# Modulation sums as fp32 products on TensorE, weight quarter ahead of x, first values chunk in the opening

## The chip, the cores and the metric

The kernel runs on all 8 cores of one Trainium2 chip, every core the same program on its own share of the query rows. The metric is the device time of the slowest core in microseconds (us), the median of several runs. TensorE is called PE here, VectorE DVE, ScalarE ACT, GpSimd POOL and SyncE SP, as in the profile.

## What is computed

One residual block over 2048 positions of width 1024 (reference, cut):

```python
ada = silu(c) @ w_ada + b_ada            # c: one row of 1024; w_ada: 1024 x 3072
shift, scale, gate = split(ada, 3)
h = layernorm(x) * (1 + scale) + shift
proj = h @ w_in                          # 4104 columns: q, k, v, gate of 4 heads A and 8 heads B, and 8 forget logits
ya = diff_attention(...)                 # 4 heads, softmax of two maps, p0 - lam * p1
yb = forgetting_attention(...)           # 8 heads, bias from running sums of log_sigmoid(forget logits)
y = concat([ya * silu(ag), yb * silu(bg)]) @ w_out
x = layernorm(alpha * x + gate * y) * ln_g + ln_b
```

## The kernel before

Each core normalises all 2048 rows of x and projects keys and values for all of them, but queries and outputs only for its own 256. Heads are worked in 8 groups (4 of kind A, 4 pairs of kind B). x is cut into 4 chunks of 512 rows (`ch`), the width into 8 steps of 128 (`k`). fp32 operands of the projections are split into a high and a low part (`h_hi`, `h_lo`, `w_hi`, `w_lo`), so one step of a projection is three matmuls of 512 columns. A projection is called by kind and group: K (keys), Q, V (values), G (gates); K(0) and V(0) below are those of group 0.

**The opening** comes ahead of the first scores. A tile `t` is a pair (ch, k), and `tile_at` gives the order. For each tile PE transposes four 128 x 128 squares of normalised x into a ring of three banks (`transpose_x`, L1397); ACT modulates it into `modulated` (L728) and for tiles 0 to 13 writes the high part (`top`, L732); DVE writes the high part of the others (L974); POOL writes the low part (L650); and PE multiplies the tile with the key weights of group 0 (`key_products`, L1490). A transpose of tile t waits for the high part of tile t-3. PE issues transposes three tiles ahead (`AHEAD`). Each half chunk `forget_logits` (L1507) adds eight small fp32 matmuls, four at a time beside each other in 32-column strips (eight entries of the trace a call). Chunks 0 and 1 (`PAIRED`, 16 tiles) are interleaved by quarters of the width, since shift and scale come in quarters (`PIECES`, two steps k each); then chunks 2 and 3 follow, eight tiles each.

The statistics of a chunk are eight `bn_stats` on DVE (L942), an aggregate (L950), Ln and Exp on ACT (L709, L711), a Newton step on DVE (L957 to L961), and the normalisation itself shared by DVE (L968) and ACT (L797). All engines are in-order and the order on each is written out by hand.

**Shift and scale.** `w_ada` comes in four quarters of 8 transfers (k) of 256 KB. DVE multiplies and adds them up, 32 instructions (`sum_piece`, L1008 to L1021); the shift columns of the first quarter are summed by PE (`shift_step`, L1411). Then `modulation_columns` (L1418) sums over the partitions with small matmuls, and DVE adds the bias (`modulation`, L1023).

**SP's queue** issues all loads in one order: columns, chunk 0 of x, constants, chunk 1, weight block 0, the four quarters of `w_ada` (with a small transfer behind the first), chunk 2, selectors, block 1, chunk 3 behind the last sum. **Weight blocks** (K, Q, V, G of a group) have three raw and low slots and two high slots (`hi_slot`).

**Behind the opening** each group runs one fixed PE order: V of chunks 0 to 3 with the scores among them, G, K of the next group, Q, and the values products `values` (L1601). In group 0 the running sums of the forget logits (`running_sums`, L1543) stand behind K(1) chunk 0, and `decay_columns` on DVE (L1133) behind `mix_maps` (L1219).

Of the kernel before, what the change touches and what calls it, by code (L numbers as in the profile page):

```python
# [22 lines left out]
P = 128  # L23
# [74 lines left out]
def projection_jobs():  # L98
    jobs = []
    for ch in range(NC):  # L100
        jobs.append(("K", 0, ch))
    jobs.append(("Q", 0, 0))
    for g in range(GROUPS - 1):
        jobs += [("V", g, ch) for ch in range(NC)] + [("G", g, 0)]
        jobs += [("K", g + 1, ch) for ch in range(NC - 1)] + [("Q", g + 1, 0), ("K", g + 1, NC - 1)]

    return jobs + [("V", GROUPS - 1, 0), ("G", GROUPS - 1, 0)] + [("V", GROUPS - 1, ch) for ch in range(1, NC)]


def misc_uses():  # L110
    uses = [("ZT", 0, pair) for pair in range(NC // 2)]
    for g in range(GROUPS):
        uses.append(("VT", g, 0))
# [31 lines left out]
def hi_slot(b):  # L145
# [7 lines left out]
    if g == 0:  # L153
        return 0 if kind == "V" else 1
# [26 lines left out]
def build(nc, x, x_own, columns, early_cols, w_blocks, w_out, rel_bias, w_ada, w_gate, ln_g, ln_b, consts,  # L181
          selectors, out, gate_scratch):
    ctx = ExitStack()
    with ctx:
# [29 lines left out]
        v_t = sb("v_t", [P, 2, CH])  # L214
        y_t = sb("y_t", [P, GROUPS, NQ])
# [5 lines left out]
        with ExitStack() as early:  # L221
# [4 lines left out]
            rel_diag = early.enter_context(nc.sbuf_tensor("rel_diag", [P, SEL * A_HEADS], F32))  # L226
        scores = sb("scores", [P, NTT // 2, 2, FOLD])
# [44 lines left out]
        ada_acc = sem("ada_acc")  # L272
# [111 lines left out]
        def norm_on_dve(ch, j):  # L384
            return j < (TPC // 2, 0, TPC // 2, 1)[ch]
# [7 lines left out]
        shift_row = k_t[0:1, 0:PK * P]  # L393
# [3 lines left out]
        IN_PIECE, PAIRED = 2 * PK, 2 * KT  # L397
# [34 lines left out]

        AHEAD = 3
# [18 lines left out]

        def w_lo_on_dve(b):

            return b > 0 and (b % 2 == 0 or b == 1)
# [80 lines left out]
        def _(sp):  # L536
# [12 lines left out]
            load_x(0)  # L549
            sp.dma_start(consts_sb[:, :], consts).then_inc(consts_in, 16)  # L550
# [32 lines left out]
            for b in range(2, 7):  # L583
# [48 lines left out]
        def _(pool):  # L632
            pool.memset(rel_diag[:, :], 0.0).then_inc(rel_zero, 1)
# [4 lines left out]
            def split_lo(b):  # L638

                for part in range(2):  # L640
                    ks = w_part(part)
                    pool.wait_ge(w_hi_done, 2 * b + part + 1)
                    pool.tensor_tensor(w_lo[:, b % 3, ks], w_raw[:, b % 3, ks], w_hi[:, hi_slot(b), ks].bitcast(F32), ALU.subtract).then_inc(w_ready_p, 1)  # L643
# [8 lines left out]
            pool.wait_ge(norm_ready, 2)  # L652
# [5 lines left out]
            for t in range(NC * KT):  # L658
                if not lo_on_dve(t):
# [41 lines left out]
        def _(act):  # L701
# [11 lines left out]
            def split_hi(b):  # L713
# [4 lines left out]
                for part in range(2):  # L718
                    act.activation(w_hi[:, hi_slot(b), w_part(part)], w_raw[:, b % 3, w_part(part)], ACT.Copy).then_inc(w_hi_done, 1)  # L719
# [81 lines left out]
            inverse_deviation(1)  # L801
            split_hi(0)
            normalize(1, range(TPC - 1))
            act.wait_ge(ada_rows, 1)
            act.activation(shift_row, misc[0:1, 0:PK * P], ACT.Copy).then_inc(ada_copied, 1)
            normalize(1, range(TPC - 1, TPC))
            for t in range(PAIRED):
                if t % IN_PIECE == 0:
                    act.wait_ge(mod_ready, 2 * (t // IN_PIECE + 1))
# [979 lines left out]
```

## Time and profile before

| | us |
|---|---|
| median of 3 runs | 628.94 (628.31 to 629.34) |
| profiled execution | 630.1 |
| its span on the slowest core (core 3) | 628.2 |
| spans of the 8 cores | 624.4 to 628.2 |
| busy PE / DVE / ACT / POOL | 586.0 / 397.2 / 241.7 / 193.0 |

The span runs from the first to the last instruction of a core. A row of the timeline gives the start, the duration, the engine, the line and operation, the tiles written and read, the count, and in brackets how long the engine sat idle before it and what ended that. Ends of matmuls are modelled, so rows of PE overlap a little. The granted clock is given as a share of 2.4 GHz.

### The profile page before, as it was taken

Reading aid. Unit: us, or ns where it says so; the run is one execution under the profiler, and the core shown is the slowest. Engines: PE = TensorE matmul, PEld = TensorE weight load, DVE = VectorE, ACT = ScalarE, POOL = GpSimd, SP = SyncE. Lnnn points to the kernel's source line nnn. Section 1 sums busy time; section 2 is a strip of 40 time slices with the busy share of each in tenths; the row PEclk is TensorE's granted clock in tenths of the full one; section 3 lists DMA queues with packets and bytes.
Section 4 is the critical chain, followed back from the end, with each engine's and each line's share of the span. In section 5 each row is a group of like instructions: output and inputs, shape, how many; then the busy total and the mean of one; then the engine's idle time right before and its main releaser. Section 6 shows DMA issues by size and latency. Waiting matters only on the chain.

```text
span 628.2 us, 9729 instructions; the slowest of 8 cores (624.4 to 628.2 us)
## 1 busy us (share of the span) xinstructions
PE 586.0 (93%) x3482; PEld 475.2 (76%) x3482; DVE 397.2 (63%) x964; ACT 241.7 (38%) x574; POOL 193.0 (31%) x205
## 2 busy tenths in 40 slices
PE   0579799999999999999999999999999999999994
PEld 0256566888878887888788878887888788878773
DVE  3887855478748865786578757615651565145867
ACT  0666754260235114511343155314540454045800
POOL 0157373071016301540136012600270028013830
PEclk9969989999999999999999999999999999999998
DMA  7999202020202111120203020201020202015701
GB/s 219 325 300 298 83 2 67 1 84 2 83 2 74 44 54 49 47 72 18 85 17 101 18 69 0 68 1 69 0 68 1 68 2 68 0 34 181 256 1 67
DMA packets 22864, 47.11 MB, mean 75 GB/s; under 512 B 2336, under 2 KB 6688, under 8 KB 22816
## 3 DMA queue, kind: packets, MB, share of 16 engines
q1 hardware_dynamic: 22816, 46.48, 23.3%
q8 instruction: 28, 0.46, 0.3%
q14 instruction: 20, 0.16, 0.1%
HBM read 45.42 MB, written 1.05 MB: 74 GB/s over the span
## 4 chain that ended last, share of the span: by engine, by line
PE 84%; SPq 4%; POOL 4%; DVE 3%; DMA 2%; ACT 2%; issue 1%; DVEq 0%; POOLq 0%
PE proj L1472 20%; PE proj L1474 19%; PE proj L1473 19%; PE st L1566 6%; PE po L1614 3%; SPq L554 2%; PE misc L1598 2%; DMA w_ada_sb<-in_w_ada 2%; PE po L1620 2%; PE st L1405 2%; POOL acc_den L680 1%; POOL late_hi_r L685 1%; PE proj L1501 1%; PE po L1591 1%; PE proj L1503 1%
## 5 line engine op out<-in xcount | busy, mean ns | idle before, releaser
L1472 PE MATMUL proj<-h_hi,w_hi 128*128 128x512 f32 (+1 forms) x608 | 241.6, 397 | 0.0
L1474 PE MATMUL proj<-h_hi,w_lo 128*128 128x512 f32 (+1 forms) x608 | 224.6, 369 | 0.0
L1473 PE MATMUL proj<-h_lo,w_hi 128*128 128x512 f32 (+1 forms) x608 | 224.5, 369 | 0.0
L1472 PEld LDWEIGHTS proj<-h_hi,w_hi 128*128 128x128 f32 x608 | 114.6, 188 | 21.7 <-issue 5.5
L1474 PEld LDWEIGHTS proj<-h_hi,w_lo 128*128 128x128 f32 x608 | 114.5, 188 | 20.1
L1473 PEld LDWEIGHTS proj<-h_lo,w_hi 128*128 128x128 f32 x608 | 114.9, 189 | 14.9 <-issue 0.7
L643 POOL TENSOR_TENSOR w_lo<-w_raw,w_hi 128x512 fp32r<-128x512 f32 x32 | 40.4, 1285 | 254.5 <-ACT w_hi L719 229.7
L680 POOL TENSOR_TENSOR acc_den<-scores,acc_den 128x448 f32<-128x448 f32 (+6 forms) x104 | 83.5, 802 | 14.9
L741 ACT ACTIVATE k_t<-proj 128x512 f32<-128x512 f32 x32 | 19.1, 596 | 145.2 <-PE proj L1474 141.5
L1152 DVE TENSOR_TENSOR st<-st,table 128x32 f32<-128x32 f32 (+1 forms) x128 | 26.5, 207 | 53.2 <-PE st L1566 52.9
L987 DVE TENSOR_TENSOR w_lo<-w_raw,w_hi 128x512 fp32r<-128x512 f32 x32 | 26.7, 875 | 47.9 <-ACT w_hi L719 47.9
L1180 DVE TENSOR_TENSOR scores<-scores,po 128x512 f32<-128x512 f32 (+15 forms) x128 | 46.4, 428 | 13.5 <-PE po L1591 13.5
L782 ACT ACTIVATE scores<-scores 128x512 f32<-128x512 f32 (+15 forms) x128 | 44.6, 421 | 18.5 <-DVE scores L1180 17.6
L777 ACT ACTIVATE scores<-st,decay 128x256 f32<-128x256 f32 (+15 forms) x128 | 35.9, 394 | 35.7 <-DVE acc_max L1166 35.7
L1566 PEld LDWEIGHTS st<-q_t,k_t 64*128 64x128 f32 x512 | 36.3, 187 | 11.0 <-issue 7.8
L1566 PE MATMUL st<-q_t,k_t 64*128 64x160 f32 (+15 forms) x512 | 43.8, 310 | 0.7 <-ACT scores L777 0.7
L773 ACT ACTIVATE scores<-st 128x512 f32<-128x512 f32 (+7 forms) x64 | 20.7, 408 | 46.1 <-DVE acc_max L1159 46.1
L1166 DVE SCALAR_TENSOR_TENSOR acc_max<-st,decay,acc_max 128x240 f32<-128x240 f32 (+14 forms) x120 | 36.7, 347 | 2.4 <-DVE st L1152 0.2
L719 ACT ACTIVATE w_hi<-w_raw 128x512 fp32r<-128x512 f32 x64 | 36.7, 627 | 2.9 <-DMA w_raw<-in_w_blocks 2.8
L1405 PE MATMUL st<-consts_sb,early_hi 128*128 128x128 f32 x64 | 12.0, 331 | 22.0 <-ACT early_hi L797 20.1
L671 POOL COPY acc_den<-scores 128x32 f32<-128x32 f32 x8 | 1.7, 210 | 95.5 <-ACT scores L782 95.5
L1159 DVE TENSOR_TENSOR acc_max<-st,acc_max 128x480 f32<-128x480 f32 (+14 forms) x60 | 25.5, 425 | 5.8 <-DVE st L1152 0.4
(212 smaller groups left out, 781.9 us busy)
## 6 DMA issues: line engine op xcount, KB each, us to landing
w_raw<-in_w_blocks SPq DMA_DIRECT2D x32, 512.0 KB, 4.0
w_ada_sb<-in_w_ada SPq DMA_DIRECT2D x32, 256.0 KB, 12.0
early_hi<-in_x SPq DMA_DIRECT2D x8, 512.0 KB, 11.8
y_t<-in_w_gate SPq DMA_DIRECT2D x16, 256.0 KB, 3.2
late_lo<-in_x SPq DMA_DIRECT2D x4, 512.0 KB, 9.5
late_hi<-in_w_out SPq DMA_DIRECT2D x4, 512.0 KB, 6.5
late_lo<-in_w_out SPq DMA_DIRECT2D x4, 512.0 KB, 7.9
y_t<-in_x SPq DMA_DIRECT2D x2, 512.0 KB, 11.8
```

What stands on the lines that cost most here:

```text
L643: pool.tensor_tensor(w_lo[:, b % 3, ks], w_raw[:, b % 3, ks], w_hi[:, hi_slot(b), ks].bitcast(F32), ALU.subtract).then_inc(w_ready_p, 1)
L680: pool.tensor_tensor(part, score_tile(t), part, ALU.add).then_inc(den_step, 1)
L719: act.activation(w_hi[:, hi_slot(b), w_part(part)], w_raw[:, b % 3, w_part(part)], ACT.Copy).then_inc(w_hi_done, 1)
L777: act.activation(dst[:, m, :], src[:, m, :], ACT.Identity, bias=decay[:, t, head:head + 1]).then_inc(s_out, 1)
L782: act.activation(score_tile(t), score_tile(t), ACT.Exp).then_inc(prob_ready, 1)
L987: dve.tensor_tensor(w_lo[:, b % 3, ks], w_raw[:, b % 3, ks], w_hi[:, hi_slot(b), ks].bitcast(F32), ALU.subtract).then_inc(w_ready_d, 1)
L1166: ins = dve.scalar_tensor_tensor(far[:, m, :], part[:, m, :], col, far[:, m, :], ALU.add, ALU.max)
L1180: dve.tensor_tensor(score_tile(t), score_tile(t), by_map(po)[:, :, OWN * t:NQ], ALU.subtract).then_inc(sub_done, 1)
L1472: pe.matmul(out_ap, w_hi[:, hi_slot(b), k, :], hi, start=(k == 0), stop=False)
L1473: pe.matmul(out_ap, w_hi[:, hi_slot(b), k, :], lo, start=False, stop=False)
L1474: ins = pe.matmul(out_ap, w_lo[:, b % 3, k, :], hi, start=False, stop=(k == KT - 1))
L1566: ins = pe.matmul(dst[:, m, :], k_t[rows, t * P:(t + 1) * P], q_t[rows, OWN * t:NQ], start=True, stop=True)
```

## The change

The parts are these. (1) The 32 sums on DVE and `shift_step` go. `modulation_rows(q)` on PE multiplies a quarter of `w_ada` (8 steps) by SiLU(c), which stands in the first column of 32-column weights that are zero otherwise (`silu_pad`), four steps beside each other in four strips; DVE copies the 512 columns out (`take_rows`), and `modulation_columns` sums over the partitions, strips included. (2) SP loads the first quarter of `w_ada` ahead of chunk 0, and block 0 and the second quarter ahead of chunk 1. (3) Tiles run as chunk 0 k 0 to 3, chunk 1 k 0 to 3, then quarters of both. (4) V(0) of chunk 0 is projected in two steps at each of the tiles k 0 to 3 of chunk 2, from a third high slot (`first_v`), whose split stands ahead of chunk 2 on ACT and POOL. (5) Group 0 is put in another order, without that projection.

```diff
     def norm_on_dve(ch, j):
-        return j < (TPC // 2, 0, TPC // 2, 1)[ch]
+        return j < (TPC // 2, TPC // 2, TPC // 2, 1)[ch]
-    tile_at = [(ch, k) for q in range(PIECES) for ch in range(2) for k in range(q * PK, (q + 1) * PK)]
+    tile_at = [(ch, k) for ch in range(2) for k in range(2 * PK)]
+    tile_at += [(ch, k) for q in range(2, PIECES) for ch in range(2) for k in range(q * PK, (q + 1) * PK)]
...
# SP
-        load_x(0)
-        sp.dma_start(consts_sb[:, :], consts).then_inc(consts_in, 16)
-        load_x(1)
-        load_block(0)
-        load_ada(0)
-        sp.dma_start(early_sb[:, :], early_cols).then_inc(early_in, 16)
-        for q in range(1, PIECES):
+        load_ada(0)
+        load_x(0)
+        sp.dma_start(consts_sb[:, :], consts).then_inc(consts_in, 16)
+        load_block(0)
+        load_ada(1)
+        sp.dma_start(early_sb[:, :], early_cols).then_inc(early_in, 16)
+        load_x(1)
+        for q in range(2, PIECES):
             load_ada(q)
         load_x(2)
+        load_block(2)
...
-        load_block(1)
-        sp.wait_ge(ada_rows, 1)
-        sp.wait_ge(ada_acc, PIECES * KT)
-        load_x(3)
+        sp.wait_ge(ada_rows, PIECES)
+        load_x(3)
+        load_block(1)
...
# POOL
-        pool.wait_ge(norm_ready, 2)
+        pool.wait_ge(norm_ready, 1)
         split_lo(0)
...
         for t in range(NC * KT):
+            if t == PAIRED:
+                pool.wait_ge(norm_ready, 3)
+                split_lo(2)
...
# ACT
+            if t == first_of_piece[1] + PK:
+                inverse_deviation(1)
+                normalize(1, range(TPC))
...
         inverse_deviation(2)
+        take_k(0, 0)
+        split_hi(2)
         normalize(2, range(TPC))
-        take_k(0, 0)
+        take_k(0, 1)
...
# DVE
+        def take_rows(q):
+            dve.wait_ge(ada_rows, q + 1)
+            dve.tensor_copy(piece_sum(q), po[:, :]).then_inc(ada_copied, 1)
...
         for ch in range(2):
+            take_rows(ch)
+            modulation(ch)
             for n in range(2 * TPC):
                 half_stats(ch, n)
             statistics(ch)
...
-        for n in range(2, PIECES * KT):
-            sum_piece(n)
...
+        for q in range(2, PIECES):
+            take_rows(q)
+            modulation(q)
+        for n in range(2 * TPC):
             half_stats(2, n)
...
# PE
+        def modulation_rows(q):
+            if q:
+                pe.wait_ge(ada_copied, q)
+            for half in range(KT // LANES):
+                for i in range(LANES):
+                    k, rows = half * LANES + i, slice(i * LANE, (i + 1) * LANE)
+                    pe.wait_ge(ada_in[q * KT + k], 16)
+                    ins = pe.matmul(po[rows, :], silu_pad[:, k, :], w_ada_sb[:, q, k, :], start=(half == 0), stop=(half == 1))
+            ins.then_inc(ada_rows, 1)
...
+        modulation_rows(0)
+        modulation_columns(0)
+        pe.wait_ge(consts_in, 16)
+        for t in range(AHEAD):
             transpose_x(t)
+        modulation_rows(1)
...
-        columns_at = {1: 1, IN_PIECE + 1: 2, 2 * IN_PIECE + 1: 3}
+        rows_at, columns_at = {4: 2, 7: 3}, {2: 1, 6: 2, 9: 3}
+        next_chunk = tile_at.index((1, 0))
...
+            if t == next_chunk:
+                for u in range(next_chunk, next_chunk + AHEAD):
+                    transpose_x(u)
+            if t in rows_at:
+                modulation_rows(rows_at[t])
...
+            if ch == 2 and k < KT // 2:
+                project("V", 0, 0, steps=range(2 * k, 2 * k + 2))
+            if ch == 3 and k == 1:
+                turn_v(0, 0)
             key_products(t)
-            if k % LANES == LANES - 1:
+            if (ch, k) == (NC - 1, KT - 2):
+                forget_logits(ch, 0)
+            if k % LANES == LANES - 1 and (ch, k) != (NC - 1, LANES - 1):
                 forget_logits(ch, k // LANES)
...
+            if g == 0:
+                project("K", 1, 0)
+                project("K", 1, 1, between=lambda k: running_sums() if k == 2 else None)
+                spread_sum(0)
+                project("K", 1, 2)
+                project("Q", 1)
+                project("K", 1, 3, between=two_values)
```

On DVE and ACT, group 0 changes with it: the split of block K(1) stands ahead of the maxima's subtraction, and `silu_gate(0)`, `take_running_sums` and `decay_columns` stand ahead of `mix_maps(0)`.

## Rows read from the trace of the kernel before

**Rows 1.** PE's timeline of core 3, single rows of opening and group 0

```profile
20.11 1.94 PE L1405 MATMUL st<-consts_sb,early_hi 128*128 128x128 f32 x8 [20.11 <-ACT early_hi L797]
...
37.83 1.84 PE L1427 MATMUL st<-ones,k_t 128*128 128x1 f32 x8 [2.58 <-DVE k_t L1020]
...
47.97 0.48 PE L1501 MATMUL proj<-h_hi,w_hi 128*128 128x512 f32 x1
...
50.24 0.48 PE L1501 MATMUL proj<-h_hi,w_hi 128*128 128x512 f32 x1
...
54.44 0.95 PE L1427 MATMUL st<-ones,k_t 128*128 128x1 f32 x8
...
55.64 0.48 PE L1501 MATMUL proj<-h_hi,w_hi 128*128 128x512 f32 x1
...
56.77 0.48 PE L1501 MATMUL proj<-h_hi,w_hi 128*128 128x512 f32 x1
...
63.89 1.85 PE L1445 MATMUL po<-rel_diag,sel_sb 128*128 128x16 f32 x16
66.16 1.50 PE L1405 MATMUL st<-consts_sb,early_hi 128*128 128x128 f32 x12 [0.42 <-issue]
...
99.67 0.39 PE L1472 MATMUL proj<-h_hi,w_hi 128*128 128x256 f32 x1
...
106.49 0.39 PE L1472 MATMUL proj<-h_hi,w_hi 128*128 128x512 f32 x1
...
107.17 0.39 PE L1472 MATMUL proj<-h_hi,w_hi 128*128 128x512 f32 x1
```

**Rows 2.** The chain that ended last, core 3: start, duration, what

```profile
79.27 1.87 PE st L1515 x8
...
87.07 0.99 PE st L1515 x8
...
104.00 1.77 PE st L1566 x16
```

**Rows 3.** DVE's timeline of the opening, core 3

```profile
12.90 2.50 DVE L942 BATCH_NORM_STATS2 stats<-early_hi 128x6 f32<-128x512 f32 x4 [2.36 <-DMA early_hi<-in_x]
...
36.94 0.75 DVE L1020 SCALAR_TENSOR_TENSOR k_t<-w_ada_sb,silu_c,po 128x512 f32<-128x512 f32 x1 [0.49 <-DMA w_ada_sb<-in_w_ada]
...
51.32 0.75 DVE L1020 SCALAR_TENSOR_TENSOR k_t<-w_ada_sb,silu_c,po 128x512 f32<-128x512 f32 x1
...
59.25 0.43 DVE L950 BATCH_NORM_AGGREGATE mean_var<-stats 128x2 f32<-128x12 f32 x4
...
75.41 0.81 DVE L974 TENSOR_SCALAR h_hi<-st,scale,shift 128x512 fp32r<-128x512 f32 x1
```

**Rows 4.** Windows of core 3: length, PE busy, granted clock, DMA share, GB/s

```profile
20.00:21.00 1.00, 0.90 (x5) 1.00 0.79 283
...
36.00:37.00 1.00, 0.00 (x0) 0.50 0.91 254
...
45.00:46.00 1.00, 1.00 (x8) 0.91 1.06 348
```

**Rows 5.** Transposes, early on core 0 and late on core 3: ns min/median/max

```profile
L1405 PE MATMUL st<-consts_sb,early_hi x8: 421/421/448, 19.0 to 20.5; 128*128 128x128 f32 x8
...
L1405 PE MATMUL st<-consts_sb,late_lo x32: 270/272/329, 83.5 to 94.1; 128*128 128x128 f32 x32
```

**Rows 6.** Who waited for whom on PE, 64 to 104 us: total, times, longest

```profile
PE proj L1501 <- POOL h_lo L650: 3.3, 5, 1.3
PE st L1405 <- DVE h_hi L974: 1.3, 1, 1.3
```

**Rows 7.** DVE's timeline of group 0, core 3

```profile
141.82 0.37 DVE L1126 SCALAR_TENSOR_TENSOR y_t<-work 128x128 f32<-128x128 f32 x1
...
168.20 0.42 DVE L1210 TENSOR_TENSOR work<-po,work 128x256 f32<-128x256 f32 x1 [1.74 <-PE po L1614]
```

**Rows 8.** POOL's timeline of group 0, core 3

```profile
129.57 12.47 POOL L680 TENSOR_TENSOR acc_den<-scores,acc_den 128x448 f32<-128x448 f32 x14
```

More of the change, by code:

```diff
@@ L99, in projection_jobs @@
     jobs = []
-    for ch in range(NC):
-        jobs.append(("K", 0, ch))
-    jobs.append(("Q", 0, 0))
+    jobs += [("K", 0, 0), ("K", 0, 1), ("V", 0, 0), ("K", 0, 2), ("K", 0, 3), ("Q", 0, 0)]
     for g in range(GROUPS - 1):
-        jobs += [("V", g, ch) for ch in range(NC)] + [("G", g, 0)]
+        jobs += [("V", g, ch) for ch in range(0 if g else 1, NC)] + [("G", g, 0)]
         jobs += [("K", g + 1, ch) for ch in range(NC - 1)] + [("Q", g + 1, 0), ("K", g + 1, NC - 1)]
@@ L110, in misc_uses @@
 def misc_uses():
-    uses = [("ZT", 0, pair) for pair in range(NC // 2)]
+    uses = [("ZT", 0, 0), ("VT", 0, 0), ("ZT", 0, 1)]
     for g in range(GROUPS):
-        uses.append(("VT", g, 0))
+        if g:
+            uses.append(("VT", g, 0))
         if 1 <= g <= A_HEADS:
@@ L451, in h_split, with split_rank @@
             return h_ready_d if mine else h_ready_p, sum(lo_on_dve(u) == mine for u in range(t + 1))
+        def split_rank(b):
+            return (0, 2, 1)[b] if b < 3 else b
         def w_lo_on_dve(b):
-            return b > 0 and (b % 2 == 0 or b == 1)
+            return b > 0 and b != 2 and (b % 2 == 0 or b == 1)
         def w_split(b, part):
@@ L581, in load_gate @@
                 sp.dma_start(gate_w, w_gate[k, :, half * CH:(half + 1) * CH]).then_inc(gate_w_in, 16)
-            for b in range(2, 7):
+            for b in range(3, 7):
                 load_block(b)
@@ L718, in split_hi @@
                 for part in range(2):
-                    act.activation(w_hi[:, hi_slot(b), w_part(part)], w_raw[:, b % 3, w_part(part)], ACT.Copy).then_inc(w_hi_done, 1)
+                    act.activation(hi_of(b)[:, w_part(part)], w_raw[:, b % 3, w_part(part)], ACT.Copy).then_inc(w_hi_done, 1)
             def modulate(t):
@@ L833, in _ @@
             take_z(1)
-            split_hi(2)
             take_q(0)
@@ L1099, in _ @@
                     take_z(0)
+                if ch == 3 and k == 3:
+                    take_v(0, 0)
             split_w_lo(1)
@@ L1457, in take_misc, with project @@
                 return misc
-            def project(kind, g, ch=0, before=None, between=None):
+            def project(kind, g, ch=0, before=None, between=None, steps=range(KT)):
                 n, b = job(kind, g, ch), block_of(kind, g)
-                dst = take_bank(n)
+                dst = take_bank(n) if 0 in steps else proj[n % 2]
                 whole = kind in "KV"
                 out_ap = dst[:, :] if whole else dst[:, 0:NQ].rearrange("p (t j) -> p t j", j=OWN)
-                for k in range(KT):
+                for k in steps:
                     if before:
@@ L1652, in _ @@
             for g in range(GROUPS - 1):
+                ahead = 0 if g else 1
                 if g:
@@ L1655, in _ @@
                 else:
-                    project("V", g, 0, between=lambda k: score_step(g, k))
-                project("V", g, 1, before=lambda k: score_step(g, KT + k))
-                turn_v(g, 0)
+                    project("V", g, 1, between=lambda k: score_step(g, k))
+                project("V", g, 1 + ahead, before=lambda k: score_step(g, KT + k))
+                turn_v(g, ahead)
                 def maxima(k):
@@ L1666, in maxima @@
                         spread_max(g)
-                project("V", g, 2, between=maxima)
-                turn_v(g, 1)
-                project("V", g, 3, between=lambda k: turn_v(g, 2) if k == 4 else None)
+                project("V", g, 2 + ahead, between=maxima)
+                turn_v(g, 1 + ahead)
+                if g:
+                    project("V", g, 3, between=lambda k: turn_v(g, 2) if k == 4 else None)
                 project("G", g, between=lambda k: turn_v(g, 3) if k == 5 else None)
```

156 lines of the change are left out of this document (66 added, 90 removed).

## The prediction

> **What bounds the kernel now.** Over the whole span PE is the busy engine (586.0 us of 628.2, DVE 397.2), so I first asked where PE isn't busy. The slices of the page put almost all of its idle time ahead of 100 us; from the first scores on (104.00, [rows 2]) PE's timeline has no gap of a microsecond before the last group. So the time of the core is the end of the opening plus a nearly fixed stretch of PE work: 628.2 - 104.0 = 524.2 us. The other cores have the same remainder and start their scores up to 3.8 us sooner, which is the spread of the spans. The change can act in two ways only: it moves the start of the scores, and it takes PE work out of the remainder.
>
> Then I read the opening on PE's timeline. The first transposes start at 20.11, which is 4.7 us behind the end of the statistics of chunk 0 (12.90 + 2.50 = 15.40) [rows 1, 3]. PE then stops and goes, with one K product done, until it waits for the second quarter's sum and goes on at 37.83; that quarter's last transfer lands at about 36.9 [rows 1, 3]. From 37.83 PE is busy without a real gap to 65.7, the first 7.3 us of it at the low clock: the granted clock is 0.50 in the window at 36 and 0.91 in that at 45 [rows 4]. Transposes of chunk 2 (tile 16) start at 66.16, Q(0) starts at 99.67 [rows 1]. Between these two PE has stalls behind DVE and POOL [rows 6] and a second low stretch (a call of forget logits takes 1.87 us at 79.27, 0.99 at 87.07 [rows 2]).
>
> **Unit prices.** One tile in the steady stretch, transposes and three products, is 56.77 - 55.64 = 1.13 us. With a call of forget logits it is 50.24 - 47.97 = 2.27, so a call adds 1.14. One step of a projection is (107.17 - 106.49) = 0.68 us, and a chunk of V is 8 steps, 5.5 us. Eight column sums take 0.95 us at the high clock and 1.84 at the low one [rows 1]. `modulation_rows` is not in the trace, but it has the form of two calls of forget logits (32-column fp32 weights, 512 columns, four strips): 2 x 0.99 plus one change of form, 2.1 us, and at the low clock 2 x 1.87 = 3.7 [rows 2]. Bounds: 2.0 to 3.9. Eight fp32 matmuls one behind the other would be up to four times that; I exclude it, since the strips of the same form overlap in the trace.
>
> **Part 1 and 2, sums and loads: when does PE start in earnest?** The 32 sums of DVE (0.75 each, [rows 3]) leave, but the last ends at 52.1 [rows 3] beside a PE that is full, so by themselves they are worth nothing on the path. What counts is the new order. Landing goes by bytes: 2.1 MB are in at 12.9 and 9.25 MB at 36.9 [rows 3], that is 3.36 us per MB. In the new order the first quarter is in at 13, chunk 0 (4.24 MB) at 20, the second quarter (7.0 MB) at 29.4, chunk 1 (9.27 MB) at 37.
> - The first rows follow their transfers (14); a copy of 512 columns, taken like one sum of that size, 0.75; columns 1.84; bias, estimated, 0.3: 17. DVE waits for that ahead of the statistics of chunk 0. Those end at the later of 17 + 5.0 and 20 + 2, about 22.3. Transposes 4.7 later: 27.0. Before it was 20.1: chunk 0 pays 6.9 us for the quarter ahead of it.
> - Three tiles of transposes at the low clock, 1.94/2 each [rows 1]: 29.9. `modulation_rows(1)`, whose data is in: 3.7, to 33.6. Tile 3's transposes, products of tiles 0 and 1, columns of the second quarter: 0.5 + 1.4 + 0.95, to 36.4. Bias 0.3.
> - Here is the added wait that matters: DVE runs `take_rows(1)` and `modulation(1)` ahead of the statistics of chunk 1. Behind that wait stand eight `bn_stats` (5.0 us; 4 take 2.50, [rows 3]) and then 4.7 us to the first transposes: 36.7 + 5.0 + 4.7 = 46.4. ACT stands behind it too, at tile 4. PE meanwhile does tiles 2 and 3 and one forget call and is idle from about 42.
> - From 46.4 PE has work without a gap, as before from 37.83. The stretch from there to the end of the fourth columns (54.44 + 0.95 = 55.4) took 17.6 us. The new one lacks the products of tiles 1 to 3 (2.0), a forget call (1.14) and one set of columns (0.95), and has two more `modulation_rows` (4.2): the same 17.6, low stretch included. So the fourth columns end at 64.0, 8.6 us later.
>
> The low clock of this start is read from durations: transposes take 421 ns at 19 us and 272 late in the opening [rows 5], though the granted clock stands at 1.00 in the window at 20 [rows 4]; I go by the durations. The Trainium skill, "TensorE: Matmul & The Clock Gate", Part 1, says that the throttled state is the default and activity releases it, and by that rule the durations are right and the column is only unset so early. By the column the early transposes and rows would take some 3 us less, of which the landing of the second quarter gives back one, and the result would be 627.8; it is in the range either way.
>
> **Part 3, from there to chunk 2.** DVE starts the statistics of chunk 2 only behind `modulation(3)`: 0.3 + 5.0 + 0.43, then as before from the end of the aggregate (59.68) to tile 16's transposes (66.16) 6.5: 12.2 us, so 76.2. PE's own work in it is 4 x 1.13 + 3 x 0.68 + 1.14 + 1.85 = 9.6, so it idles 2.6 us. Before it was 55.4 to 66.16, 10.8. Tile 16 is 10.0 us late. Chunk 3's load waits for the fourth rows (about 60) and lands by 69, well ahead of its statistics. Block 2 lands by 60, and its splits on ACT and POOL lie in the time in which DVE makes the statistics and PE waits; without that cover they would cost up to the time that POOL needs for two halves.
>
> **Part 4, V(0) of chunk 0 in chunk 2.** From tile 16 to Q(0) took 33.5 us. The work in it at the high clock is 3 x 0.45 (transposes of a tile are 1.13 - 0.68) + 13 x 1.13 + 3 x 0.68 + 5 x 1.14 + 0.45 (`turn_z`) = 24.2; 9.3 are stalls and low clock (the waits list 4.6 of it [rows 6], less than the gaps between starts, as ends are modelled). With V (5.5) and its turning (0.45) in it PE has 30.2 us of its own. DVE had the high part of the fourth tile ready 10.1 us behind tile 16's first transposes (75.41 + 0.81 [rows 3]) and PE now needs 10.2 to get there, so PE binds; the moved forget call also fills the wait ahead of the last tile. I take 30.2, with nothing stalled; the other bound is 33.5 + 5.95. Q(0) at 106.4 against 99.7: 6.8 us later.
>
> **Part 5, group 0.** It loses the same 5.5 + 0.45 = 5.95 us of PE. Does something else end last there? The log of the forget gates was ready 38.2 us behind the scores' start (142.2) [rows 7]; PE now wants it at 38.7 - 5.5 + 2.0 = 35.2. DVE's and ACT's part of it no longer waits behind a V chunk and the split of K(1), some 2 to 4 us, so the stall is 0 to 1.2; I take 0. POOL's sums end at 142.0 [rows 8], 38.0 behind the start, and PE wants them at 38.7 in both orders. DVE waited 1.74 for the values products at 168.2 [rows 7]; its chain now ends some 8 us behind the mixing and still ahead of PE by 2 to 3. So all 5.95 are saved.
>
> **Sum.** 6.8 - 5.95 = +0.85 us. Span 629.1; the profiled execution lies 1.9 above its span (630.1 against 628.2) and 1.2 above the median of the runs, so the median is 628.94 + 0.85 = 629.8.
>
> **Rivals.**
> - *The start is better than the worst case* (0.25). If chunk 0 lands 1 us sooner and PE's low stretch behind 46 is short or absent (its cost before: half of 7.3, 3.6 us), the sum is 1 + 3.3 lower: 625.5. For it: the cores differ by 3.8 us in just this. Against: PE is idle for some 4 us ahead of the start, as before.
> - *The whole saving arrives* (0.10). If DVE free of its sums lets the opening end where it did, at 99.7, only -5.95 is left: 623.0. For it: V fills stalls. Against: the two waits of DVE behind PE's columns, above.
> - *A new low stretch* (0.20), slower than before. The 2.6 us of idle time ahead of tile 16, behind waits for DVE's late high parts of tiles 14 and 15, could lower the clock for chunk 2 as the stalls before 76 us did: 2.4 to 3.6 us of loss in a stretch that is now full of work, 633. It decides if the granted clock falls to 0.50 behind 70 us.
> - *V doesn't hide* (0.05). If DVE and POOL still pace chunk 2 and V comes on top, Q(0) is up to 3 us later still: also 633.
> - The forecast itself 0.40, with 627.6 to 632 as its own range (T of chunk 1 at 45 to 48, unit prices, 0 to 1.2 us in group 0).
>
> **Range and chances.** 623.5 to 634.5 leaves out about a half of the second rival and the tails. A measurement of this kernel tells about 0.2%, 1.26 us, from no change. Faster: 0.25 + 0.10 + 0.02 of the forecast's own; within: 0.20; slower: 0.18 + 0.25.
>
> **What would show it.** In the changed profile: first transposes of chunk 0 near 27, those of chunk 1 near 46 with PE idle ahead of them, the fourth columns' end near 64, chunk 2's transposes near 76, Q(0) near 106, no wait for POOL in the K products of chunk 2, and 518 us from the first scores to the end. I am wrong if chunk 1's statistics start well ahead of 36, if `modulation_rows` takes more than 4 us, if the clock differs from 7 us low behind 46, or if group 0 has a new wait of PE at the running sums.

## The result and the profile after

The changed kernel takes 630.39 us (median of 20 runs, 629.82 to 631.47), the kernel before, run beside it on the same chip, 628.74 us. Three slow executions of the kernel before, at 640.71 to 690.64 us, are left out of the ratio, which is 1.0029, interval 1.0022 to 1.0037: slower by 1.8 us. The profiled execution took 629.82 us, its longest span is 628.0 us (core 4). The forecast was 629.8.

The page of the changed kernel: span, busy time of each engine, granted clock in 40 slices, and the chain that ended last by engine.

```profile
span 628.0 us, 9776 instructions; the slowest of 8 cores (625.8 to 628.0 us)
PE 594.8 (95%) x3532; PEld 476.2 (76%) x3532; DVE 381.2 (61%) x937; ACT 239.8 (38%) x571; POOL 196.4 (31%) x208
PEclk9579899999999999999999999999999999999998
PE 90%; DVE 5%; DMA 2%; ACT 1%; issue 1%; POOL 0%; SPq 0%; DVEq 0%; ACTq 0%; POOLq 0%
```

PE is busy 8.8 us longer than before and DVE 16.0 us less: the sums have changed engine. They pay for it in the opening. PE's timeline of core 4, with the rows that answer to [rows 1]:

```profile
14.26 1.02 PE L1439 MATMUL st<-ones,k_t 128*128 128x1 f32 x8 [0.87 <-DVE k_t L1034]
25.00 2.79 PE L1418 MATMUL st<-consts_sb,early_hi 128*128 128x128 f32 x12 [9.72 <-ACT early_hi L811]
27.73 3.06 PE L1431 MATMUL po<-w_ada_sb,silu_pad 128*32 128x512 f32 x16
...
32.60 0.95 PE L1439 MATMUL st<-ones,k_t 128*128 128x1 f32 x8
...
43.16 0.41 PE L1418 MATMUL st<-consts_sb,y_t 128*128 128x128 f32 x2 [2.16 <-issue]
...
45.37 2.77 PE L1431 MATMUL po<-w_ada_sb,silu_pad 128*32 128x512 f32 x16
...
52.47 1.92 PE L1431 MATMUL po<-w_ada_sb,silu_pad 128*32 128x512 f32 x16
...
57.80 0.95 PE L1439 MATMUL st<-ones,k_t 128*128 128x1 f32 x8
...
70.62 2.44 PE L1418 MATMUL st<-consts_sb,early_hi 128*128 128x128 f32 x12 [0.40 <-DVE early_hi L988]
...
104.76 0.39 PE L1483 MATMUL proj<-h_hi,w_hi 128*128 128x256 f32 x1
...
109.03 1.30 PE L1596 MATMUL st<-q_t,k_t 64*128 64x256 f32 x10
```

The first transposes start at 25.00 (20.11 before), tile 16's at 70.62 (66.16), Q(0) at 104.76 (99.67). A `modulation_rows` takes 3.06, 2.77 and 1.92 us; the following windows of the same core say why it isn't one price (length, PE busy, granted clock, DMA share, GB/s):

```profile
26.00:28.00 2.00, 2.00 (x13) 0.50 1.06 368
...
30.00:32.00 2.00, 2.00 (x16) 0.99 0.97 299
44.00:46.00 2.00, 2.00 (x11) 0.50 1.08 362
...
72.00:74.00 2.00, 2.00 (x13) 0.50 0.00 0
```

The first two calls (27.73 and 45.37) run partly at the low level (0.50, that is 1.2 GHz), the last (52.47) wholly at the high one. The fourth window is new as a stretch: on five of the eight cores chunk 2 now begins at the low clock, behind PE's idle time ahead of tile 16.

DVE is where the waits for the sums show. Rows of its timeline on core 4:

```profile
15.46 4.84 DVE L962 BATCH_NORM_STATS2 stats<-early_hi 128x6 f32<-128x512 f32 x8
...
33.58 0.16 DVE L1041 TENSOR_TENSOR shift<-st,columns_sb 128x2 f32<-128x2 f32 x1 [1.97 <-PE st L1439]
...
33.73 2.46 DVE L962 BATCH_NORM_STATS2 stats<-y_t 128x6 f32<-128x512 f32 x4
...
48.28 0.69 DVE L1034 COPY k_t<-po 128x512 f32<-128x512 f32 x1 [6.18 <-PE po L1431]
51.38 0.16 DVE L1041 TENSOR_TENSOR shift<-st,columns_sb 128x2 f32<-128x2 f32 x1 [2.40 <-PE st L1439]
...
54.46 0.69 DVE L1034 COPY k_t<-po 128x512 f32<-128x512 f32 x1 [2.85 <-PE po L1431]
58.79 0.16 DVE L1041 TENSOR_TENSOR shift<-st,columns_sb 128x2 f32<-128x2 f32 x1 [3.64 <-PE st L1439]
...
58.93 4.84 DVE L962 BATCH_NORM_STATS2 stats<-early_hi 128x6 f32<-128x512 f32 x8
```

Before, DVE summed each transfer as it landed, beside PE ([rows 3]); now it idles 6.18, 2.40, 2.85 and 3.64 us, behind PE, which comes to a quarter's sums only when its queue does.

**All cores, not one.** In the execution profiled before, core 3 began its scores 1.1 us behind the next one and 2.7 us behind the median of the cores; in that of the changed kernel seven of eight begin within 1.1 us of each other. So the slowest cores hide part of the loss. The table has the medians of the eight cores of each profiled execution: start of tile 16's transposes, start of the first scores, and from there to the first scores of group 1; the time is the ratio to the kernel before.

| kernel | time | tile 16 | first scores | tile 16 to scores | group 0 |
|---|---|---|---|---|---|
| before | 1 | 64.6 | 101.3 | 37.0 | 64.1 |
| changed | 1.0029 | 70.6 | 108.9 | 38.2 | 58.4 |
| V part alone | 0.9912 | 64.8 | 102.7 | 37.8 | 58.4 |
| sums and loads alone | 1.0101 | 70.5 | 106.7 | 36.3 | 64.1 |

108.9 - 101.3 = +7.6, group 0 gives 5.65 back (64.07 to 58.42), about +2.0 is left, and the runs show +1.8. The rest of the document uses these columns.

### The profile page after: what moved, and what is told of

It is laid out like the page before. It is cut to its first block, busy times and chain, and to the rows that moved or that the text cites. A ratio compares the mean times of both kernels' runs of the same rounds, so it can differ in the third digit from the quotient of the medians.

```text
span 628.0 us, 9776 instructions; the slowest of 8 cores (625.8 to 628.0 us)
## 1 busy us (share of the span) xinstructions
PE 594.8 (95%) x3532; PEld 476.2 (76%) x3532; DVE 381.2 (61%) x937; ACT 239.8 (38%) x571; POOL 196.4 (31%) x208
## 4 chain that ended last, share of the span: by engine, by line
PE 90%; DVE 5%; DMA 2%; ACT 1%; issue 1%; POOL 0%; SPq 0%; DVEq 0%; ACTq 0%; POOLq 0%
PE proj L1483 21%; PE proj L1485 20%; PE proj L1484 20%; PE st L1596 6%; PE po L1643 3%; PE po L1637 3%; PE st L1418 2%; PE misc L1503 2%; DVE stats L962 2%; PE po L1431 2%; DMA w_ada_sb<-in_w_ada 1%; PE po L1621 1%; PE proj L1520 1%; PE proj L1737 1%; PE st L1534 1%
## 5 line engine op out<-in xcount | busy, mean ns | idle before, releaser
L1483 PE MATMUL proj<-h_hi,w_hi 128*128 128x512 f32 (+1 forms) x576 | 228.0, 396 | 0.0
L1484 PE MATMUL proj<-h_lo,w_hi 128*128 128x512 f32 (+1 forms) x576 | 212.3, 369 | 0.0
L1483 PEld LDWEIGHTS proj<-h_hi,w_hi 128*128 128x128 f32 x576 | 108.7, 189 | 20.6 <-issue 5.3
L1484 PEld LDWEIGHTS proj<-h_lo,w_hi 128*128 128x128 f32 x576 | 109.0, 189 | 14.5 <-issue 1.0
L694 POOL TENSOR_TENSOR acc_den<-scores,acc_den 128x448 f32<-128x448 f32 (+6 forms) x104 | 81.9, 787 | 14.9
L755 ACT ACTIVATE k_t<-proj 128x512 f32<-128x512 f32 x32 | 19.1, 597 | 144.5 <-PE proj L1485 140.4
L1194 DVE TENSOR_TENSOR scores<-scores,po 128x512 f32<-128x512 f32 (+15 forms) x128 | 46.4, 430 | 12.3 <-PE po L1621 12.3
L1007 DVE TENSOR_TENSOR w_lo<-w_raw,w_hi 128x512 fp32r<-128x512 f32 x30 | 25.1, 876 | 43.3 <-ACT w_hi L733 43.3
L1596 PEld LDWEIGHTS st<-q_t,k_t 64*128 64x128 f32 x512 | 36.3, 187 | 10.8 <-issue 7.8
L1637 PEld LDWEIGHTS po<-scores,v 128*128 128x128 f32 x128 | 23.3, 188 | 5.0
## 6 DMA issues: line engine op xcount, KB each, us to landing
early_hi<-in_x SPq DMA_DIRECT2D x8, 512.0 KB, 11.9
y_t<-in_x SPq DMA_DIRECT2D x2, 512.0 KB, 12.2
```

The source lines that it names most:

```text
L694: pool.tensor_tensor(part, score_tile(t), part, ALU.add).then_inc(den_step, 1)
L1194: dve.tensor_tensor(score_tile(t), score_tile(t), by_map(po)[:, :, OWN * t:NQ], ALU.subtract).then_inc(sub_done, 1)
L1483: pe.matmul(out_ap, hi_of(b)[:, k, :], hi, start=(k == 0), stop=False)
L1484: pe.matmul(out_ap, hi_of(b)[:, k, :], lo, start=False, stop=False)
L1596: ins = pe.matmul(dst[:, m, :], k_t[rows, t * P:(t + 1) * P], q_t[rows, OWN * t:NQ], start=True, stop=True)
L1637: ins = pe.matmul(po[:, OWN * t:NQ], v[:, t, :], score_tile(t)[:, 0, :], start=(t == 0), stop=(t == NTT - 1))
```

## Experiments

All are compared with the kernel before, run beside them. Where two experiments are compared, the two ratios are, or milestones that are medians over the eight cores of one execution each.

**1. The V part alone.** The kernel before, plus:

```diff
+                if ch == 2 and k < KT // 2:
+                    project("V", 0, 0, steps=range(2 * k, 2 * k + 2))
+                if ch == 3 and k == 1:
+                    turn_v(0, 0)
```

with `first_v`, its load and split ahead of chunk 2, the moved forget call, and the new order of group 0. The sums are those of before, fp32 on DVE; nothing in this kernel is in bf16.

> The kernel before with only the second half of the change: V(0) of chunk 0 projected within chunk 2, the unneeded K, Q and V heads of group 0 put in their new order; modulation sums in bf16 pieces and the old load order as they were. Theory A (the opening and group 0 are two separate accounts): the eight V products fall partly into PE's waits for GpSimd's h_lo tiles in chunk 2, the stretch from tile 16 to Q(0) grows from 33.5 by 0 to 1.5 us, and group 0 from its first scores to scores(1) shrinks from 64.1 to about 58.7, so 623 to 625 us. Rival B (the work is only moved): the opening grows by what group 0 loses, 628 to 629 us. Rival C (ScalarE's copy of v_t waits for turn_z(0) and holds back modulate 22 and 23): tile 16 to Q(0) grows by 1.5 to 2.5 us, 625 to 626.

Measured: 624.26 us, ratio 0.9912 (0.9898 to 0.9925). Tile 16 is where it was; from there to the scores 37.8 against 37.0, group 0 58.4 against 64.1. Theory A holds: 5.95 us of PE work put into chunk 2 cost 0.8 us there. Windows of core 4 from tile 16 to Q(0), the kernel before first (length, PE busy, granted clock, DMA share, GB/s):

```profile
63.90:96.70 32.80, 27.61 (x157) 0.95 0.11 32
```

```profile
63.90:97.50 33.60, 31.64 (x185) 1.00 0.11 31
```

Two things took the work up. PE was idle for 5.2 us of this stretch and is so for 2.0 now, and the low clock that the kernel before has in it (0.95 as a mean over 32.80 us, which is some 3.3 us at 0.50) is gone, which gives back about half of those 3.3 us.

**2. The sums and loads alone.** The changed kernel with V(0) of chunk 0 and group 0 in their old place.

> The changed kernel with V(0) of chunk 0 and group 0 put back to their old place: only the fp32 modulation sums, the new loads and the new tile order. Theory A: the later first transposes (25.0 against 20.1) and later statistics of chunk 2 stay whole, the first scores come 4 to 6 us later on the slowest core, and nothing gives them back: 633 to 635 us. Rival B (the later start costs nothing on its own, V's eight products caused the delay of Q(0)): 628.5 to 630 us. Rival C (between them, since the slowest core before was 1 to 3 us behind the others in its first scores): 631 to 633 us.

Measured: 636.25 us, ratio 1.0101 (1.0087 to 1.0115); a little over the upper end of A. Tile 16 comes at 70.5, as in the changed kernel. So the two halves are accounts of +1.0% and -0.9%. Together they give 1.0013, the changed kernel 1.0029. The 1.0 us between them is not clear of the intervals, but the profiles have it too: from tile 16 to the scores the halves alone add 0.8 and -0.7 us, both together 1.3. Experiment 3 looks for this 1.1 us.

**3. The copy of V's scratch one k later.**

```diff
-                if ch == 2 and k == KT - 3:
+                if ch == 2 and k == KT - 2:
                     take_v(0, 0)
```

> The changed kernel with ScalarE's copy of v_t (take_v(0, 0)) issued one k later in chunk 2, behind modulate of tiles 22 and 23 rather than ahead of them. Theory A: the copy waits 1.8 us for turn_z(0) and holds back two tiles' modulate, GpSimd's h_lo of them and PE; without it Q(0) comes 1 to 2 us earlier than 104.8: 628.5 to 629.5 us. Rival B (GpSimd's h_lo chain is bound from tile 16 on by its own work of one tile each): within 0.3 us of the changed kernel, 630.2. Rival C: the copy of V's scratch comes late and the transposes of V hold up Q(0): 631.

Measured: 629.49 us, ratio 0.9998 (0.9988 to 1.0007), against 1.0029. That is 1.9 us by the two ratios, 1.1 us by the medians of the spans. Tile 16 to scores falls from 38.2 to 37.3 on the median of the cores. The wait that goes is this one, in timelines of the changed kernel, core 4: ACT's first, then POOL's.

```profile
86.65 0.60 ACT L768 ACTIVATE v_t<-proj 128x512 f32<-128x512 f32 x1 [1.80 <-PE misc L1495]
87.15 0.77 ACT L742 ACTIVATE more_mod<-st,shift,scale 128x512 f32<-128x512 f32 x1
```

```profile
88.84 2.52 POOL L661 TENSOR_TENSOR h_lo<-more_mod,h_hi 128x512 fp32r<-128x512 f32 x2 [2.87 <-DVE h_hi L994]
```

V's copy waits for the turning of the forget logits, which free `v_t`; modulate of tiles 22 and 23 stands behind it on ACT, DVE's high parts and POOL's low parts behind that, and PE waits for POOL. In the kernel with the later copy, core 4, ACT does tile 22 first and waits less (the edit moves the copy behind tile 22 only, not behind 23 as expected):

```profile
84.68 0.76 ACT L742 ACTIVATE more_mod<-st,shift,scale 128x512 f32<-128x512 f32 x1
86.51 0.60 ACT L768 ACTIVATE v_t<-proj 128x512 f32<-128x512 f32 x1 [1.06 <-PE misc L1495]
```

Theory A holds.

**4. Statistics of chunk 2 into DVE's wait.** `take_rows(3)`, then four `half_stats(2, n)`, then `modulation(3)` and the other four.

```diff
-            for q in range(2, PIECES):
-                take_rows(q)
-                modulation(q)
-            for n in range(2 * TPC):
+            take_rows(2)
+            modulation(2)
+            take_rows(3)
+            for n in range(4):
+                half_stats(2, n)
+            modulation(3)
+            for n in range(4, 2 * TPC):
                 half_stats(2, n)
```

> The changed kernel with four of the eight halves of chunk 2's statistics on VectorE ahead of modulation(3), in the time in which VectorE waits 3.6 us for PE's fourth columns. Theory A (VectorE's chain from the fourth columns to tile 16's transposes, 11.9 us, sets the opening): the chain shortens by four half statistics of 0.6 us each, 2.4 us, and tile 16 and Q(0) come 2 to 2.5 us earlier: 627.5 to 628.5 us. Rival B (chunk 2's x lands too late, the statistics wait for its loads ahead of modulation(3), which then comes late): 630 to 632 us. Rival C (GpSimd bounds chunk 2 whenever tile 16 starts): within 0.5 of 630.4.

Measured: 629.16 us, ratio 0.9991 (0.9982 to 1.0), a gain of 0.4% on the changed kernel by the two ratios and of 1.3 us by the medians of the spans. Theory A misses: tile 16 comes only 1.0 us earlier (69.6), not 2 to 2.5. DVE's chain is shorter by 2.4, but another wait stands in it, in DVE's timeline of this kernel, core 3:

```profile
62.34 0.42 DVE L970 BATCH_NORM_AGGREGATE mean_var<-stats 128x2 f32<-128x12 f32 x4
63.73 1.53 DVE L994 TENSOR_SCALAR h_hi<-st,scale,shift 128x512 fp32r<-128x512 f32 x2 [0.97 <-ACT more_mod L742]
```

The high parts of tiles 14 and 15 wait for ACT. DVE binds this stretch, with ACT less than 1.5 us behind.

**5. Is it the load order?** Two kernels put x first again, with the sums on PE: x of chunks 0 and 1 ahead of the quarters, statistics of both chunks first on DVE, tiles interleaved as before.

```diff
-            load_ada(0)
             load_x(0)
...
+            load_x(1)
+            load_block(0)
+            load_ada(0)
...
-            rows_at, columns_at = {4: 2, 7: 3}, {2: 1, 6: 2, 9: 3}
+            rows_at, columns_at = {2: 1, 6: 2, 10: 3}, {3: 1, 7: 2, 11: 3}
```

> The changed kernel (fp32 sums on TensorE, V of chunk 0 in chunk 2) with the load order and tile order of before: x of chunks 0 and 1 ahead of all weight quarters, VectorE's statistics of both chunks ahead of the first sums, tiles of the two chunks interleaved by quarter. Theory A (what the change loses in the opening is the order: chunk 1's x lands last and its statistics stand behind the second quarter's sums on VectorE; the sums themselves are covered): first transposes at 20, tile 16's transposes at 63 to 66 as before instead of 69 to 71, first scores at 101 to 104: 623 to 625 us. Rival B (the price is TensorE's, three times 1.9 to 3.1 us in its queue): tile 16 at 69 to 71 whatever the order, 629 to 631 us. Rival C (half of each): tile 16 at 67, 626 to 628 us.

> The changed kernel with x's loads first, the interleaved tiles, the late copy of v_t and two half statistics of chunk 2 ahead of the fourth modulation. Theory A (the three gains lie on one path and add up): tile 16 at 62 to 65, from tile 16 to the first scores 37.3 us, 621.5 to 624 us, at least as fast as the version with the old sums. Rival B (PE pays for the sums): 628 to 630 us.

Measured: 637.88 us, ratio 1.0129 (1.0101 to 1.0156), and 637.00, ratio 1.0111 (1.0086 to 1.0135) with the two further moves. Both miss, above even rival B. The first transposes are back at 18.5, but tile 16 comes at 78.4. In DVE's timeline on core 2 the copies of the sums follow each other at 9.4 to 10.2 us:

```profile
45.26 0.69 DVE L1031 COPY k_t<-po 128x512 f32<-128x512 f32 x1 [9.38 <-PE po L1426]
...
55.50 0.69 DVE L1031 COPY k_t<-po 128x512 f32<-128x512 f32 x1 [7.99 <-PE po L1426]
...
64.91 0.69 DVE L1031 COPY k_t<-po 128x512 f32<-128x512 f32 x1 [7.14 <-PE po L1426]
```

Before, the columns follow each other at 8.9 and 7.7 us (37.83, 46.77 and 54.44 on PE, core 3). I had put the sums behind two tiles of the quarter ahead, and those wait for ACT and POOL.

**6. The sums one to two tiles earlier in PE's queue**, the first quarter's ahead of the third tile's transposes.

```diff
-            for t in range(AHEAD):
+            for t in range(PK):
                 transpose_x(t)
             modulation_rows(0)
+            for t in range(PK, AHEAD):
+                transpose_x(t)
             modulation_columns(0)
...
-            rows_at, columns_at = {2: 1, 6: 2, 10: 3}, {3: 1, 7: 2, 11: 3}
+            rows_at, columns_at = {1: 1, 4: 2, 8: 3}, {2: 1, 6: 2, 10: 3}
```

> As the version with x's loads first, but each quarter's fp32 sums stand two tiles earlier in TensorE's queue (ahead of the products of tiles 1, 4 and 8 instead of 2, 6 and 10, their columns ahead of 2, 6 and 10). Theory A (the 9.3 to 10.3 us from one quarter's columns to the next in that version are a chain through TensorE's queue: sums, copy, columns, two tiles split at 1.3 us each, and only then the next sums; the landing of a quarter takes 7 us): the spacing falls to 7 to 8 us, the fourth columns come at 53 to 55 instead of 66, tile 16's transposes at 65 to 68, and the time is 624 to 627 us. Rival B (the sums themselves are too slow on TensorE): the spacing stays above 9 us and the time above 634 us.

> The same with the late copy of v_t and two half statistics of chunk 2 ahead of the fourth modulation. Theory A: another 1 to 2 us less than without them, 622.5 to 625.5 us. Rival B (the earlier sums leave no time in which VectorE is idle): the same as without them within 0.5 us.

Measured: 629.82 us, ratio 1.0018 (1.0009 to 1.0028), and 626.96, ratio 0.9980 (0.9971 to 0.9989). The difference to experiment 5, 7.0 us by the two ratios with tile 16 8.2 us earlier, comes from the place in PE's queue alone, so the chain through that queue is shown. But the spacing is still 8.4 us and tile 16 comes at 70.2, not 65 to 68. PE's timeline, core 3:

```profile
36.60 3.61 PE L1426 MATMUL po<-w_ada_sb,silu_pad 128*32 128x512 f32 x16
...
41.34 0.95 PE L1434 MATMUL st<-ones,k_t 128*128 128x1 f32 x8
...
49.81 1.05 PE L1434 MATMUL st<-ones,k_t 128*128 128x1 f32 x8
...
58.17 0.95 PE L1434 MATMUL st<-ones,k_t 128*128 128x1 f32 x8
```

With the loads of before the second columns come at 41.34 instead of 37.83 [rows 1], behind 3.61 us of sums at the low clock, a copy and a tile. So A holds for the queue and fails for the loads: x first or the quarter first, tile 16 comes at 70. The version with the two moves is 2.4 us faster by the ratios and beats the kernel before; it has tile 16 at 67.3. In its profile 1.8 us of that stand already at the fourth columns, ahead of both moves, and the first transposes are 1.2 us earlier. That part is a spread between the two profiled executions, so the profiles don't show how the gain of the runs divides between the moves.

**7. Chunk 1's statistics ahead of the second quarter on DVE**, in the changed kernel:

```diff
-                take_rows(ch)
-                modulation(ch)
+                if ch == 0:
+                    take_rows(ch)
+                    modulation(ch)
                 for n in range(2 * TPC):
                     half_stats(ch, n)
+                if ch == 1:
+                    take_rows(ch)
+                    modulation(ch)
```

> The changed kernel with the eight half statistics of chunk 1 on VectorE ahead of the copy of the second quarter's sums and its modulation; loads as they are. Theory A (chunk 1's transposes, at 43.2, wait for a chain that begins only after PE's second columns at 33.6; VectorE idles 7.0 us before): the statistics run as x lands (its last load at 33.9), tile 8's transposes come 1 to 2 us earlier, and the end with them: 628.5 to 629.5 us. Rival B (the second half of chunk 1's x lands at 34, so nothing moves, and modulate of tiles 2 and 3 comes 2 to 3 us later): 630 to 631.5 us.

Measured: 632.81 us, ratio 1.0043 (1.0028 to 1.0059), 0.9 us over the changed kernel by the two ratios, whose intervals overlap. The profiles are clearer: tile 16 comes 2.5 us later, and the medians of the spans lie 2.4 us apart. DVE's timeline, core 4:

```profile
31.26 1.28 DVE L962 BATCH_NORM_STATS2 stats<-y_t 128x6 f32<-128x512 f32 x2 [6.44 <-DMA y_t<-in_x]
...
36.08 1.29 DVE L962 BATCH_NORM_STATS2 stats<-v 128x6 f32<-128x512 f32 x2 [0.65 <-DMA v<-in_x]
37.29 0.67 DVE L1034 COPY k_t<-po 128x512 f32<-128x512 f32 x1
```

Rival B is right in its mechanism, and the time lies above its range: chunk 1 lands from 31.3 to 36.1 here, so the statistics gain little, and the copy of the second quarter stands behind them at 37.29 (30.93 in the changed kernel). The wait that I had named for the late chunk 1 was worth less than what it protects.

**8. The sums' own price, doubled.**

```diff
-                for half in range(KT // LANES):
+                for half in list(range(KT // LANES)) * (2 if q > 1 else 1):
```

> The changed kernel with the sixteen (eight by two halves) fp32 matmuls of the third and the fourth quarter's sums issued twice in a row, the second time over the first. Theory A (in the changed kernel TensorE's time for the sums of quarters 2 and 3 lies on the path to tile 16): one more price each, 2.8 and 1.9 us, 4 to 5 us in all, 634 to 635.5 us. Rival B (the path there is VectorE's and the landings', the sums lie beside it): under 1 us more, 630.4 to 631.4 us. Rival C (only the last of them is on the path): 2 us, 632 to 632.7.

Measured: 652.94 us, ratio 1.0395 (1.0372 to 1.0418), which no theory had. The opening answers the question: third columns at 51.4 (50.4 in the changed kernel, medians), fourth at 60.55 (57.8), tile 16 at 73.4 (70.6). This execution also started sooner, with chunk 1's transposes at 42.5 against 43.2. Counted on each core from those transposes, tile 16 comes 30.9 us behind instead of 27.5, 3.4 us more, of which 1.7 lie ahead of the third columns and 1.7 between the third and the fourth. PE's timeline, core 3, with both issues of each quarter in one row:

```profile
45.01 4.32 PE L1431 MATMUL po<-w_ada_sb,silu_pad 128*32 128x512 f32 x32
...
53.66 3.64 PE L1431 MATMUL po<-w_ada_sb,silu_pad 128*32 128x512 f32 x32
```

So the second issues of both quarters are on the path whole. Theory A is right in kind; its sum was too high because both second issues cost 1.7 us, the price at the high clock, not 2.8 and 1.9. On cores 0, 1, 6 and 7 that is all: their spans are 628.1 to 631.6 us, with a median 3.5 us above that of the changed kernel. The other four last 649.6 to 650.6, from another cause. Windows of core 3 and core 6 of this kernel:

```profile
core 3: us, PE busy (x), PEclk, DMA share, GB/s
...
84.00:90.00 6.00, 6.00 (x31) 0.81 0.00 0
...
200.00:240.00 40.00, 40.00 (x179) 0.81 0.17 47
240.00:300.00 60.00, 60.00 (x350) 0.99 0.18 58
```

```profile
core 6: us, PE busy (x), PEclk, DMA share, GB/s
...
84.00:90.00 6.00, 6.00 (x35) 1.00 0.02 4
...
200.00:240.00 40.00, 40.00 (x220) 1.00 0.21 70
```

**9. What beats both.** The V part alone with the later copy, and the changed kernel with three moves (later copy, four statistics of chunk 2 early, second columns ahead of tiles 0 and 1):

```diff
-            rows_at, columns_at = {4: 2, 7: 3}, {2: 1, 6: 2, 9: 3}
+            rows_at, columns_at = {4: 2, 7: 3}, {0: 1, 6: 2, 9: 3}
```

> The kernel before with V of chunk 0 in chunk 2 and the new order of group 0 (sums and loads of before), and ScalarE's copy of v_t behind modulate of tiles 22 and 23. Theory A (the same 0.6 us as the later copy gained on every core of the changed kernel between tile 16 and the first scores, 37.8 to 37.3): 0.5 to 1 us under the kernel without the late copy, 623.3 to 623.8 us. Rival B (other waits fill the gap): 624.3 us as without it.

> The changed kernel with three moves: ScalarE's copy of v_t one k later, four half statistics of chunk 2 ahead of the fourth modulation, and TensorE's second columns ahead of the products of tiles 0 and 1. Theory A: chunk 1's transposes come 0 to 2 us earlier (its x lands at 33.9, and its statistics begin then instead of 33.7 to 36.1), tile 16 another 1 us, the first scores another 1 us: 626.5 to 628.5 us. Rival B (only the two moves that gained alone do anything, 0.9 and 1.2 us): 628 to 628.6 us.

Measured: 623.86 us, ratio 0.9902 (0.9880 to 0.9924), and 626.19, ratio 0.9962 (0.9949 to 0.9975). The later copy takes tile 16 to scores from 37.8 to 36.7 in the kernel with the old sums; in the runs the two intervals overlap, so the further gain is shown in the profiles only. The three moves bring tile 16 to 67.6 and the scores to 104.6, and beat the kernel before, but the version that leaves the sums on DVE stays 0.6% ahead: they recover a part of a loss that needn't be made. The move of the second columns wasn't run by itself.

## Why the prediction came out right, and where it didn't

The direction, the size and the mechanism (PE starts later, group 0 gives back) are those on record; single steps are not.

- **Part 1 and 2.** Chunk 0's transposes were put at 27.0 and came at 25.00, chunk 1's at 46.4 and came at 43.16. Both terms for the end of chunk 0's statistics were too large. The first quarter's modulation was done at 15.5, not 17: its columns took 1.02 us (14.26), not 1.84. And the statistics ran from 15.46 to 20.30 without a wait for a load, where the sum had the chunk landing at 20 and the statistics ending at 22.3. The price of landing was misread: the row at 12.90 [rows 3] is a wait with four of the eight half statistics still to come, so the 2.1 MB were not all in. Another 1.2 us came off up to chunk 1's transposes, half of it the price of `modulation_rows(1)`. The order of waits was right: DVE does `take_rows(1)` and `modulation(1)` (33.58) and only then chunk 1's statistics (33.73).
- **The price of `modulation_rows`** was put at 2.1 us at the high clock and 3.7 at the low one; 1.92 and 3.61 (experiment 6) were measured, and, partly low, 2.77 and 3.06. Two calls of forget logits were the right model. In the changed kernel PE was idle for 9.72 us ahead of 25.00, and the granted clock in the window from 26 to 28 is 0.50. The Trainium skill, "TensorE: Matmul & The Clock Gate", Part 1, says that the throttled state is the default, and the trace agrees.
- **The stretch to the fourth columns** was 17.6 us by the sum and 15.6 by the trace (43.16 to 58.75): I had carried over the whole low stretch of before, 7.3 us, and it lasted some 3.5 us (0.50 in the window at 44, 1.00 from 48 on). That was half of the first rival.
- **Part 3** was 12.2 and came out at 11.9 us (58.75 to 70.62). The chain on DVE is as described. Tile 16 was forecast at 76.2 and came at 70.62: three errors of one sign, 2.0, 1.2 and 2.0 us, and 0.3.
- **Part 4 failed.** I took 30.2 us from tile 16 to Q(0) with nothing stalled; it took 34.1 on core 4, more than before. One cause is the wait of ACT's `take_v` for `turn_z(0)`, with modulate of two tiles behind it; I had not asked what stands behind `v_t`, which V now shares with the logits. The later copy takes 1.1 us off (33.5 to 32.4 us on cores without a low stretch, with the sums of before). Another is the low clock at 70.6 to 74.4, which I had only as a rival, at 2.4 to 3.6 us. The first twelve transposes took 2.44 us instead of 1.50 [rows 1] and the forget call behind them 1.75 instead of 1.06, 1.6 in all. Yet the cores that have this stretch (0, 1, 3, 4 and 6) need 33.9 to 34.2 us up to Q(0), the other three 33.5 to 33.6, since these wait 0.8 us there for DVE's high part: the low clock cost some 0.5 us. The other 2.2 us remain in a kernel that has neither, the one with three moves of experiment 9, here from tile 16 to Q(0) on core 0:

```profile
68.35:100.75 32.40, 31.19 (x184) 1.00 0.00 1
```

PE is busy for 31.2 us of it at the high clock, 1.0 more than the sum, and idle for 1.2, behind DVE's high part (0.8) and POOL. So the prediction's own work of PE was too small, and "nothing stalled" was wrong.

- **Part 5.** 5.95 us were expected of group 0 and 5.65 arrived in every kernel with the V part. On core 4 of the changed kernel it was 5.35: K(1) ran at a granted clock of 0.81 from 140 to 144.5.
- **The sum.** +6.8 for Q(0) on the slowest core was +5.1 there and +7.6 at the scores on the median of the cores. The forecast was near because a start that was 5.6 us too late in the sum met a stretch that was 3.9 us too short, and because the execution profiled before had a slowest core 2.7 us off the median. That the number came out is in this part luck.
- **Rivals.** The better start occurred in part (first transposes and low stretch), the new low stretch occurred on five cores at a fraction of its price, 0.5 us. The whole saving didn't arrive: with the sums alone the kernel loses 1.0%. That V doesn't hide is refuted: it costs 0.8 us of 5.95.

What stays open: why the second columns' lateness can't be bought back with x first. Experiment 6 shows the low clock and the queue there, but not the two apart. Of the 5.9 us by which the sums and loads alone delay tile 16, experiment 8 finds the time of two quarters' sums on the path, 1.7 us each for a second issue; how the rest divides between the other two quarters, the copies and the loads isn't shown.

## What to carry to other kernels

A sum that is moved from an engine beside the critical one onto the critical engine lies on the path with its own time (1.7 us a quarter in experiment 8) and with its place in the queue (7.0 us in experiment 6): there it can't run as the data lands, and copy, columns and bias follow it one by one, so price it from the last landing to the first use. Work of PE that can be done earlier is nearly free in a stretch where PE waits for POOL and DVE and its clock falls; look for such work first (here 5.65 us for 0.8). When a buffer gets a second user, look at what stands behind its copy on the copying engine; and sum up milestones as medians over the cores, since the slowest core of one execution can hide 2.7 us.

## What the hardware showed beside

In the kernel of experiment 8, with eight more fp32 matmuls in each of two places, the last of them some 26 us ahead, four cores ran at a granted clock of 0.81 from about 84 to 240 us, which made them 18 to 22.5 us longer than the other four; all four executions of that kernel lasted 652.4 to 654.1 us. 0.81 is neither of the two levels, and PE was full in both groups of cores. The same value stands for 4 us on cores 4 and 5 of the changed kernel, here core 4:

```profile
140.00:142.00 2.00, 2.00 (x10) 0.83 0.01 3
142.00:144.00 2.00, 2.00 (x9) 0.81 0.00 0
```

There a step of a projection takes 0.79 us instead of 0.68. The Trainium skill, "TensorE: Matmul & The Clock Gate", Part 1, tells of a limiter of peak current that takes a whole die to 13/16 of the clock once a third core of it runs dense matmuls; the level agrees, but here it took cores 2 and 3 of one die and 4 and 5 of the other and left their neighbours at 1.00. The level is not of this kernel alone, where every execution had it on one or two pairs of neighbouring cores. In other kernels single executions show it: one of experiment 3's kernel took 709.04 us with a mean clock of 0.81 on all four cores of one die, and one of the kernel before, of 682.83 us, had means of 0.86 on cores 0 and 1 and 0.90 on 2 and 3. What brings it on wasn't tried.

A kernel whose time is set in the opening also spreads there: the first transposes of the same kernel lie between 17.8 and 20.1 us over the eight cores of one execution.
